# Routing from the residual, fixed and free slots apart, and several waits moved in a two-layer decoder step

**Trace summary.** The page is one execution under the profiler, slowest core; times in us unless marked ns, Lnnn a source line. Parts: engine busy times, 40 slices in busy tenths (PEclk is TensorE's granted clock), DMA queues, the critical chain, the costliest instruction groups (busy, mean ns, idle before and its releaser), DMA issues.

```text
span 1614.0 us, 31633 instructions
## 1 busy us (share of the span) xinstructions
PE 1509.5 (94%) x12739; PEld 1173.6 (73%) x12739; DVE 1049.6 (65%) x2116; ACT 827.8 (51%) x1601; POOL 319.4 (20%) x309
## 2 busy tenths in 40 slices
PE   7999987899989999999999878999869999999998
PEld 6999875799879999989998657998754322234333
DVE  6856598655246767778555986552356777777765
ACT  5445556645345454554455566453425556665654
POOL 4993224100000000059902341000000100000000
PEclk9999999999999999999999999999989999999999
DMA  8444345554874464554553555547746899999992
GB/s 350 159 173 169 131 157 188 195 193 158 308 281 167 143 211 167 172 198 161 179 167 126 168 174 196 196 157 300 287 157 235 313 377 384 391 384 351 406 345 79
DMA packets 52068, 365.14 MB, mean 226 GB/s; under 512 B 5972, under 2 KB 10644, under 8 KB 22996
## 3 DMA queue, kind: packets, MB, share of 16 engines
q1 hardware_dynamic: 49732, 355.97, 60.2%
q0 software_dynamic: 2192, 7.15, 1.3%
HBM read 338.62 MB, written 24.48 MB: 225 GB/s over the span
## 4 chain that ended last, share of the span: by engine, by line
PE 82%; DVE 11%; ACT 3%; issue 2%; DMA 2%; DVEq 0%; SPq 0%; ACTq 0%
PE ps L1204 22%; PE ps L616 16%; PE ps L617 16%; PE ps L618 16%; DVE stream L2022 3%; PE ps L594 2%; DVE proj L2083 1%; PE ps L1169 1%; DMA ring<-w_o_dram 1%; DVE wL L320 1%; PE ps L1189 1%; PE ps L1015 1%; PE ps L989 1%; PE ps L1212 1%; DMA ring<-w_v_dram 1%
## 5 line engine op out<-in xcount | busy, mean ns | idle before, releaser
L320 DVE TENSOR_TENSOR wL<-ring,wH 128x1024 fp32r<-128x1024 f32 x284 | 355.6, 1258 | 287.4 <-ACT wH L314 283.2
L616 PE MATMUL ps<-hH,wH 128*128 128x264 f32 x1344 | 389.4, 290 | 6.1 <-DVE wL L320 6.1
L617 PE MATMUL ps<-hL,wH 128*128 128x264 f32 x1344 | 382.8, 285 | 0.0
L618 PE MATMUL ps<-hH,wL 128*128 128x264 f32 x1344 | 382.2, 284 | 0.0
L314 ACT ACTIVATE wH<-ring 128x1024 fp32r<-128x1024 f32 x284 | 297.3, 1053 | 114.2 <-PE ps L618 105.4
L616 PE MATMUL ps<-projR,wH 128*128 128x264 f32 (+1 forms) x848 | 249.9, 295 | 16.7 <-DVE projR L2184 8.0
L616 PEld LDWEIGHTS ps<-hH,wH 128*128 128x128 f32 x1344 | 255.1, 190 | 11.6 <-issue 10.7
L617 PEld LDWEIGHTS ps<-hL,wH 128*128 128x128 f32 x1344 | 255.0, 190 | 0.7
L618 PEld LDWEIGHTS ps<-hH,wL 128*128 128x128 f32 x1344 | 253.9, 189 | 0.0
L617 PE MATMUL ps<-projR,wH 128*128 128x264 f32 (+1 forms) x848 | 243.8, 287 | 0.0
L618 PE MATMUL ps<-projR,wL 128*128 128x264 f32 (+1 forms) x848 | 243.0, 287 | 0.0
(11 more groups left out here) (380 smaller groups left out, 1955.4 us busy)
## 6 DMA issues: line engine op xcount, KB each, us to landing
big<-x_gu_dram SPq DMA_DIRECT2D x44, 2048.0 KB, 9.7
ring<-w_in_dram SPq DMA_DIRECT2D x56, 1024.0 KB, 4.8
big<-x_down_dram SPq DMA_DIRECT2D x22, 2048.0 KB, 9.8
ring<-w_gu_dram SPq DMA_DIRECT2D x22, 1024.0 KB, 4.8
stream<-states_dram SPq DMA_DIRECT2D x32, 512.0 KB, 3.9
ring<-w_out_dram SPq DMA_DIRECT2D x16, 1024.0 KB, 4.8
o_states_dram<-stream SPq DMA_DIRECT2D x32, 512.0 KB, 3.2
ring<-kc_dram SPq DMA_DIRECT2D x16, 1024.0 KB, 6.4
```

The costliest lines, as they stand in the source:

```text
L320: dve.tensor_tensor(wL[:, buf * PIECE:buf * PIECE + n], slot(s, half * n, n), f32(wH[:, buf * PIECE:buf * PIECE + n]), ALU.subtract).then_ ...
L616: pe.matmul(dst, wh, high(k0 + k), start=k0 + k == 0, stop=False)
L617: pe.matmul(dst, wh, low(k0 + k), start=False, stop=False)
L618: ins = pe.matmul(dst, wl, high(k0 + k), start=False, stop=k0 + k == k_all - 1)
```

**Starting point.**

| what | value |
|---|---|
| time, median of 3 runs | 1609.27 us (1607.2 to 1616.37) |
| time of the profiled execution | 1615.76 us, span 1614.0 us |
| TensorE (PE) busy | 1509.5 us, 94% |
| weight loads (PEld) busy | 1173.6 us, 73% |
| VectorE (DVE) busy | 1049.6 us, 65% |
| ScalarE (ACT) busy | 827.8 us, 51% |
| chain that ended last | PE 82%, DVE 11%, ACT 3%, issue 2%, DMA 2% |
| of it, the expert waves (L1204) | 22% |
| DMA, mean | 226 GB/s |

**Task.**

```python
def run_layer(x, state, mem_k, mem_v, pos, lp, ffn):
    y, new_state = token_mixers(rmsnorm(x, lp['norm_mix']), state, pos, lp)
    x = x + y
    x = x + cross_attn(rmsnorm(x, lp['norm_ca']), mem_k, mem_v, lp['w_ca_q'], lp['w_ca_o'])
    x = x + ffn(rmsnorm(x, lp['norm_ffn']))
    return x, new_state

def memory_kv(mem, g, w_k, w_v):
    mn = rmsnorm(mem, g)
    ...                       # k = mn @ w_k, v = mn @ w_v, for the prompt; the samples read caches

def moe_swiglu(h, w_router, w_gate, w_up, w_down):
    logits = jnp.einsum('bld,de->ble', h, w_router).astype(jnp.float32)
    top_val, top_idx = lax.top_k(logits, TOP_K)
    gate = jax.nn.softmax(top_val, axis=-1)
    combine = jnp.einsum('blk,blke->ble', gate, jax.nn.one_hot(top_idx, N_EXPERTS, dtype=jnp.float32)).astype(h.dtype)
    out = jnp.zeros_like(h)
    for e in range(N_EXPERTS):
        act = jax.nn.silu(h @ w_gate[e]) * (h @ w_up[e])
        out = out + combine[..., e:e + 1] * (act @ w_down[e])
    return out
```

**Change tried.** Five things are done, all beside the arithmetic's main volume:

- In the gates, the reciprocal over two times 264 columns is made in two halves, with three other steps between. At the head of a layer the order of weight splits, scaling and low parts is another.
- The low half of the normalised memory is made in two parts, with two weight splits, ahead of the last residual add of the mixer.
- Two of the six cached value blocks that came through the ring go to the buffer that holds the normalised input until the queries are done; the order in which the value blocks are used changes with it.
- In layer 1 the logits and the square sums are made from the residual tile by tile, with the tokens as rows and the gain folded into the router weights; the root is applied where tokens are rounded, and the gain where gathered columns are copied. The slot tables and gathers of the 256 fixed and the 512 free columns are separate, and waves 0 and 1 of the first four pieces run ahead of the free ones. Slot starts are loaded into registers several at a time.
- The turns of waves are made three after one another.

```diff
-ATTEND = "kkwk" + "kkwk" + "kkwv" + "wvvv" + "vv"
+EARLY, BESIDE = 2, 2
+VALUE_ORDER = (0, 1, 4, 2, 3, 5, 6, 7)
+ATTEND = "kkwk" + "kkwk" + "kkwv" + "wvvv"
...
+                    if n == SLOTS:
+                        sp.wait_ge(piece_done, LAYER_PIECE[l] + piece_of["q"] + KT)
+                        for b in range(BESIDE):
+                            sp.dma_start(nrm[:, b * BLOCK:(b + 1) * BLOCK], t["vc"][l, EARLY + b]).then_inc(early_in, 16)
...
-                for b in range(3):
+                for b in (0, 1, 4):
                     value_cache(b)
                 mem_value(3)
+                value_cache(2)
+                turns(3)
                 value_cache(3)
-                turns(3)
-                value_cache(4)
                 ca_value(3)
...
+                def route_part(j):
+
+                    for tt, (lo, w) in enumerate(token_tiles):
+                        n = L0 + lin_of["o"] + j
+                        pe.wait_ge(lin_free[n % 2], n // 2 + 1)
+                        ins = pe.matmul(bank(7, tt * NE, NE, w), tile(xT, j, lo, w), gwrt[:, j * NE:(j + 1) * NE], start=(j, tt) == (0, 0), stop=j == KT - 1, skip_group_check=True)
+                    if j == KT - 1:
+                        ins.then_inc(rt_pe, 1)
+                    pe.wait_ge(sq_ready, (l * NORMS + 3) * KT + j + 1)
+                    for tt, (lo, w) in enumerate(token_tiles):
+                        ins = pe.matmul(bank(6, tt, 1, w), tile(hT, j, lo, w), ones[:, 0:1], start=(j, tt) == (0, 0), stop=j == KT - 1, skip_group_check=True)
+                    if j == KT - 1:
+                        ins.then_inc(ss_ready, 1)
...
-                for k in range(KT):
-                    pe.wait_ge(h_full, (2 * l + 2) * KT + k + 1)
-                    ins = pe.matmul(bank(7, 0, NT, NE), wrt[:, k * NE:(k + 1) * NE], tile(tmp, k), start=k == 0, stop=k == KT - 1)
-                ins.then_inc(rt_pe, 1)
...
-                pe.wait_ge(rt_act, LOGIT_ROWS)
-                for tt, (lo, w) in enumerate(token_tiles):
-                    ins = pe.transpose(bank(7, 272 + tt * NE, NE, w), logit_rows[:, lo:lo + w], ident[0:NE, 0:NE])
-                ins.then_inc(rt_pe, 1)
                 token_turn(0)
                 token_turn(1)
+                pe.wait_ge(rt_act, ROUNDED)
+                pe.wait_ge(rs_ready, l * NORMS + 4)
                 pe.wait_ge(rt_dve, SELECTED)
...
+                def turn_three(c_, w0):
+
+                    cols, before = GU_COLS if c_ < GU_FULL else P, WAVES // 2 * c_
+                    if w0:
+                        pe.wait_ge(m_even, before + 2)
+                        pe.wait_ge(m_odd, before + 1)
+                    elif c_:
+                        pe.wait_ge(m_even, before)
+                        pe.wait_ge(m_odd, before)
+                    for w in range(w0, w0 + 3):
+                        n = WAVES * c_ + w
+                        pe.wait_ge(m_act, n + 1)
+                        for f in range(cols // P):
+                            ins = pe.transpose(turned(n, cols)[:, f * P:(f + 1) * P], m_a[w][:, f * P:(f + 1) * P], ident)
+                        ins.then_inc(m_turn, 1)
...
-                gather(0)
+                gather_fixed(0)
+                for p in range(FIRST):
+                    if p + 1 < FIRST:
+                        gather_fixed(p + 1)
+                    else:
+                        gather_free(0)
+                    pe.wait_ge(gx_act, p + 1)
+                    for w in range(2):
+                        wave(p, w, w, lambda part: xg(p), p == 0, False)
                 for p in range(GU_PIECES):
                     c_, ks = gu_piece(p)
                     if p < KT - 1:
-                        gather(p + 1)
-                    elif p == KT - 1:
+                        gather_free(p + 1)
+                    if p < KT - FIRST:
+                        gather_fixed(p + FIRST)
+                    if p == KT - 1:
                         slot_sums()
...
-                    for w in range(WAVES):
+                    for w in range(2 if p < FIRST else 0, WAVES):
...
-                            turn(c_ - 1, w)
+                            if w % 3 == 2:
+                                turn_three(c_ - 1, w - 2)
...
-                raw_taken(0)
-                norm(l * NORMS, lambda j: pcol(l, G_MIX + j), 2 * l, split_at=4)
+                for j, ins in enumerate(scale(l * NORMS, xT, tmp, lambda j: pcol(l, G_MIX + j))):
+                    ins.then_inc(h_full, 1)
+                    if j == 3:
+                        raw_taken(0)
+                if l == 0:
+                    split_low(dve, r)
+                    low(2 * l)
+                    split_low(dve, r)
+                else:
+                    split_low(dve, r)
+                    low(2 * l)
...
-                    st(dve.reciprocal(spd[:, :], spd[:, :]))
+                    dve.reciprocal(spd[:, 0:NT], spd[:, 0:NT])
+                    yield
+                    yield
+                    yield
+                    st(dve.reciprocal(spd[:, NT:2 * NT], spd[:, NT:2 * NT]))
...
+                def memory_low(half):
+
+                    dve.wait_ge(mem_high, l + 1)
+                    k0, n = half * KT // 2, KT // 2
+                    return dve.tensor_tensor(tiles3(projR, CA_MEMN + k0, n, 0, MEM), tiles3(proj, CA_MEMN + k0, n, 0, MEM),
+                                             f32(tiles3(projR, CA_MEMH + k0, n, 0, MEM)), ALU.subtract)
+
                 for j in range(KT):
-                    add_to_x(L0 + lin_of["out"] + j, Q0 + piece_of["out"] + 2 * j + 1, j, 2)
+                    if j == KT - 1:
+                        split_low(dve, r)
+                        memory_low(0)
+                        split_low(dve, r)
+                        memory_low(1).then_inc(mem_low, 1)
+                    add_to_x(L0 + lin_of["out"] + j, Q0 + piece_of["out"] + 2 * j + 1, j, 2 if j < KT - 1 else 0)
...
-                dve.wait_ge(mem_high, l + 1)
-                dve.tensor_tensor(tiles3(projR, CA_MEMN, KT, 0, MEM), tiles3(proj, CA_MEMN, KT, 0, MEM),
-                                  f32(tiles3(projR, CA_MEMH, KT, 0, MEM)), ALU.subtract).then_inc(mem_low, 1)
-
...
+                def places(lo, hi):
+
+                    for tt in range(3):
+                        ins = dve.tensor_scalar(place_part(tt)[:, lo:hi], iota[:, lo:hi], goal[:, tt:tt + 1], None, ALU.is_equal)
+                    st(ins)
+                    for tt in range(3):
+                        ins = dve.scalar_tensor_tensor(out=place_part(tt)[:, lo:hi], in0=iota[:, lo:hi], scalar=goal[:, 3 + tt:4 + tt],
+                                                       in1=f32(place_part(tt)[:, lo:hi]), op0=ALU.is_equal, op1=ALU.add)
+                    ins.then_inc(picks, 1)
+
+                places(0, HELD)
+                token_low(1, 0)
+                token_low(2, 0).then_inc(rt_dve, 1)
...
+                places(HELD, PLACES)
+                token_low(0, 1)
+                token_low(1, 1)
+                token_low(2, 1).then_inc(rt_dve, 1)
...
-                source = {j: dve.value_load(eid[0:1, j:j + 1], min_val=0, max_val=CELL * (NE - 1)) for j in range(FREE) if j % 4 < 3 and j != FREE - 2}
+                source = {}
+                for j0 in (0, FREE // 2):
+                    source.update(starts(mybir.EngineType.DVE, [j for j in range(j0, j0 + FREE // 2) if j % 4 < 3],
+                                         eid[0:1, j0:j0 + FREE // 2].rearrange("p (a b) -> p a b", b=4)[:, :, 0:3]))
```

More of the change, by code:

```diff
@@ L84 @@
 STEPS_OVER = 8
+HELD = FIXED * SLOT
+FIRST = 4
 (M_LESS, M_IOTA, M_TOK, M_FIRST, M_REST, M_FREE, M_EXP, M_VALID, M_STEP, M_QUAD, M_OWNER, N_MOE) = (
@@ L91, in gu_piece, with waves_until, fixed_gathers, free_gathers @@
     return (p // KT, (p % KT,)) if p < GU_FULL * KT else (GU_FULL, (2 * (p - GU_FULL * KT), 2 * (p - GU_FULL * KT) + 1))
+def waves_until(p, w):
+    if p >= FIRST:
+        return WAVES * p + w + 1
+    return 2 * p + w + 1 if w < 2 else 2 * FIRST + (WAVES - 2) * p + w - 1
+def fixed_gathers(k):
+    return k + 1 if k < FIRST else 2 * k - 1
+def free_gathers(k):
+    return 5 if k == 0 else 2 * k + 4 if k <= FIRST else k + 9
 def gu_ends(p):
@@ L443, in turned, with turned_with @@
         def turned(n, cols):
-            return bank(6 + n % 2, 0, cols)
+            return bank(6 + n % 2, n % WAVES // 2 % 2 * GU_COLS, cols)
+        def turned_with(n):
+            return n // 3 * 3 + 3
         lin_of, piece_of, n, q = {}, {}, 0, 0
@@ L553, in _ @@
                     elif kind == "v":
-                        load(t["vc"][l, b], by=(cs_v, l * NB + b + 1))
+                        load(t["vc"][l, b], by=(cs_v, l * NB + VALUE_ORDER.index(b) + 1))
                     else:
@@ L993, in value_cache @@
                 def value_cache(b):
-                    if b < EARLY:
-                        pe.wait_ge(early_in, 16 * EARLY * (l + 1))
```

(84 more changed lines are left out.)

112 lines of the change are left out of this document (54 added, 58 removed).

**Effect.** Faster: a run takes 1.7% less time than it did.

The changed kernel took 1584.42 us (median of 4 runs, 1580.98 to 1588.06), the kernel before 1611.98 us (4 runs) beside it: a ratio of 0.9831, 95% interval 0.9806 to 0.9855, or 27.6 us less. The prediction was 1587.

A forecast was written before the change was run, and what follows sets the result against it. TensorE was taken to bound the kernel, busy 1509.5 of 1614.0 us. Terms 5 + 5 + 3 + 6 + 5 summed to 24 us, 22 kept, giving 1587 us, range 1575 to 1600.

The forecast's parts named there:

- the gates' term: In the gates, the halved reciprocal lets a weight split in between, saving 3 of 7.2 us of TensorE's waits for weight splits.
- Memory's low half (5 us): Moving the memory subtraction ahead of the last residual add removes nearly all of TensorE's 5.4 us wait, about 5 us.
- value blocks (5 us): Two value blocks fetched outside the ring bring output weights' loads forward, saving about 5 of 8.0 us waiting for attention output.
- its way to slower: Value blocks delay the second value-weight load in both layers, narrow products exceed their bound: near 1620 us; slower 0.03.
- Routing, taken as 6 us net: In routing, logits from the residual and half-width tables start fixed waves earlier; net of narrow products, about 6 us gained.
- narrow products: Six per residual tile, eight tiles: about 1.4 us where the square sum took about half a microsecond; 7 us more on TensorE.
- The first wave: In routing, fixed waves start some 13 us after the last output product; eight waves (7 us) fill what was waiting.
- Turns, taken as 5 us: In the expert waves, turns in threes pay the switch once: 0.45 us less for each of twelve groups, 5 us.

**Why the prediction was right, and where its sum was not.**

The total held: 24 us were summed, 22 kept, and the kernel went from 1611.98 to 1584.42 us, 27.6 us less. That it came so near is in part luck: the gates' term was 7.4 us too small, those for the memory and the value blocks were together 8 us too large, and 3.8 us came from the mixers, which the sum does not have. The main cause of the gain is waits and half-speed stretches taken off TensorE's path, the largest single part in the gates and heads of the two layers: with these places alone put back, their stretches grew by 11.0 us. Between a trace of before (span 1614.0 us) and one of the changed kernel (1586.1 us) the 27.9 us are made up so: gates and heads 10.4, turns 6.9, routing 4.7, mixers 3.8, the memory and value blocks together 2.0 us, and 0.15 us elsewhere. Gates and turns were each undone alone and came back; routing was not undone, so its figure is a difference of stretches between the two kernels.

- **Gates and heads, taken as 3 us, measured 10.4 us.** The mechanism was right: with the reciprocal in halves (1.78 us each instead of 3.44 us in one) a weight split runs in between, and TensorE's longest wait for one there fell from 3.1 us in each layer to 1.1 and 1.2 us. The term was mis-sized most. It counted a share of the waits for weight splits, and left out the 3.8 us that TensorE waited for scaled inputs at the head of the layers. It left out the clock as well: with these places alone put back, 13.6 us beside these waits were granted 1.2 GHz (clock 0.50 to 0.51), and with the change they were at 2.4 GHz. Put back alone, they brought the kernel to 1599.74 us; of the 11.0 us in their stretches 6.1 are waits, and the other 4.9 fit the half speed.
- **Memory's low half (5 us) and value blocks (5 us), together measured as 2.0 us.** TensorE's wait for the memory fell from 5.4 to 1.5 us, 3.9 us of the 5, but with the two subtractions ahead of it the last residual add comes 0.6 us later in each layer. The wait for the attention output fell from 8.0 to 3.8 us, 4.2 us of the 5. The step that failed is that the sum took the value blocks' loads as free: with the blocks beside the ring, the cached keys took 8.8 us to land instead of 5.5, and TensorE waited for keys and value weights instead. The prediction had named this delay as its way to slower; it came, and was outweighed. With the value blocks alone put back in the ring, the stretch to the first attention output was 158.23 us in layer 0 against a mean of 163.95 us, with half-speed stretches gone as well; the medians (1583.91 against 1584.42 us) don't show that. The two parts can't be priced one by one: the memory part went with 2 us less beside the change to the value blocks, and with 9.5 us less without it (322.1 against 331.6 us for the attention stretches of both layers).
- **Routing, taken as 6 us net, measured 4.7 us.** The cost was forecast as 0.9 us for each tile with narrow products, and was 0.83 us (28.31 - 22.52 = 5.8 us for the stretch of seven adds): twelve short records took 1.23 us a tile. The first wave was forecast 13 us after the last output product, and came 15.8 us after the last residual add. That is 14.8 us earlier than before, but at the slot sums only 10.3 to 10.5 us of it were left. Before, two whole gathers lay ahead of the first wave; now only two fixed thirds do, so about 2.5 us more gathering lie behind it (two times 1.93 us less two times 0.69 us, an estimate from the gathers at full speed in the two traces). And the first two waves took 3.26 us, nearly all of it at half speed (clock 0.57 from 1182.6 to 1185.9 us), where they had taken 2.44 us. The remaining 1 us or so is not accounted for.
- **Turns, taken as 5 us, measured 6.9 us.** Undone alone, the expert stretch is 340.20 us again instead of 333.30 us. The switch costs both ways: a wave beside a turn took 1.00 us instead of 0.86 us, and a lone turn 0.37 us, where the six transposes of three turns in a row took 0.81 us. A group of three saves 0.58 us, not the estimated 0.45.
- **What no term had:** 3.8 us are in the mixers, which the change does not edit. They move by several us from one execution to the next of the same program: the second layer's took 234.66 us in one execution of the changed kernel and 240.97 us in another. Long ones go with VectorE products that begin during a GpSimd decay and wait for its end, and nearly always with stretches at half speed.

**What to carry to other kernels.**

Price a wait of TensorE with the clock that follows it, and look at the granted clock at the place before the sum is made; but don't book the clock's share as sure, since the same wait can come with or without it. When a load is moved earlier to end one wait, look at what it is put ahead of in the queue. Don't add the worths of two parts that touch the same stretch without a run that has just one of them. And where a stage's length hangs on tenths of a microsecond between two engines, cut all traces at the same instructions, and look at how far a stretch spreads where nothing in it differs: here the gates and the expert stretch agreed to 0.4 us, while four runs of one kernel spread by 6 to 7 us, and the mixers of a layer by 7 us.

**What the runs showed of the hardware.**

- A VectorE product of 128x256 with both operands in SBUF takes 0.42 us alone, and took up to 2.17 us when it began during a GpSimd operation of 1.9 us: 26 of 27 such products ended 0.28 us after that operation. Begun ahead of it, even by 0.06 us, it took 0.42 us.
- The Trainium skill, page "SBUF — State Buffer", section "Who interferes with whom", states that a VectorE instruction with two SBUF inputs contends with a GpSimd instruction that reads SBUF. The traces agree: 1.71 us against 0.42 us. The Trainium skill states in the same section that one with at most one SBUF input (outside the two-port modes) does not contend. The traces agree: a product of the same size with one operand in PSUM began during a GpSimd operation of 1.9 us 80 times over the eight traces, and took 0.42 to 0.43 us each time.
- The granted clock fell to half after some waits of 2 to 3 us of TensorE and not after others of the same length: after the 2.7 us wait for the memory it fell in the kernel before, and it did not in the changed kernel with that wait put back. What decides it is not shown here.
- Products narrow in their moving operand (8 or 1 columns) still cost about 0.1 us a record: twelve of them with 128-column weights took 1.23 us (1158.25 to 1159.48 us in the changed kernel's trace).
